# Two neighbouring column blocks in the two halves of TensorE's array, plain flips, and a reordered schedule

## The diff under test

Two neighbouring blocks of 512 columns are worked on at once: block 2n in the upper 64 rows of a PSUM bank, block 2n+1 in the lower 64, both over all k. A job now is such a pair and takes its units alternately from its two sides; gate and up of the SwiGLU are the two sides of a job `F`. The bank holds two results in place of two partial sums, so a turn is four plain transposes that fill 512 columns of PSUM, and there are 25 turns in place of 50. What follows a turn works on eight tiles of 64 tokens in place of four. In `ORDER`, `bu4` to `bu7` stand ahead of `fix0`, and the other small steps are placed anew. The last two units of the kernel come in quarters, in place of the last one.

```diff
-DEPTH_OF = {"q": KT, "g": KT, "b": HT, "l": HT, "a": HT, "o": KT, "G": KT, "U": KT, "d": FT}
-
-ORDER = ["kv", "u_turn", "b_turn", "q0:0-1", "bu0", "q0:1-2", "bu1", "q0:2-3", "bu2", "q0:3-4", "bu3", "tab0",
-         "q1:0-1", "turn q0", "q1:1-2", "past0", "q1:2-3", "tab1", "q1:3-4", "scan0 1-2",
-         "g0:0-1", "turn q1", "past1", "g0:1-2", "tab2", "scan0 2-4", "g0:2-3", "past2", "g0:3-4", "tab3", "scan0 4-5",
-         "g1:0-1", "turn g0", "past3", "g1:1-2", "scan0 5-8", "bias", "g1:2-3", "join0", "bu4", "g1:3-4", "bu5", "entry0",
-         "g2:0-1", "turn g1", "bu6", "tab4", "fix0 3-5", "g2:1-2", "bu7", "g2:2-3", "past4", "tab5", "fix0 5-8", "g2:3-4",
-         "g3:0-1", "turn g2", "past5", "tab6", "scan1 1-3", "g3:1-2", "g3:2-3", "past6", "tab7", "scan1 3-4", "g3:3-4",
-         "g4:0-1", "turn g3", "past7", "scores", "g4:1-2", "exps", "scan1 4-6", "g4:2-3", "probs", "scan1 6-8", "g4:3-4",
-         "join1", "values", "yb", "entry1", "g5:0-1", "turn g4", "skip", "g5:1-2", "fix1 3-5", "g5:2-3", "g5:3-4", "y0", "fix1 5-8",
-         "g6:0-1", "turn g5", "g6:1-4", "g7:0-1", "turn g6", "g7:1-2", "y1", "g7:2-4", "b0:0-1", "turn g7", "b0:1-2",
-         "b1:0-1", "turn b0", "b1:1-2", "b2:0-1", "turn b1", "b2:1-2", "b3:0-1", "turn b2",
-         "b3:1-2", "l0:0-1", "turn b3", "l0:1-2", "l1:0-1", "turn l0", "l1:1-2", "turn l1"]
-ORDER += chain([f"a{n}" for n in range(4)]) + ["turn a3"] + chain([f"o{n}" for n in range(4)]) + ["turn o3"]
-_ff = chain([f"{w}{n}" for n in range(DFF // NB) for w in ("G", "U")])
-ORDER += [_ff[0], "norm2"] + _ff[1:] + [f"turn U{DFF // NB - 1}"] + chain([f"d{n}" for n in range(4)]) + ["turn d3", "out"]
+DEPTH_OF = {"q": KT, "g": KT, "b": HT, "l": HT, "a": HT, "o": KT, "F": KT, "d": FT}
+FFN = DFF // NB
+
+ORDER = ["kv", "u_turn", "b_turn", "q0:0-1", "bu0", "bu1", "q0:1-2", "bu2", "bu3", "tab0", "q0:2-3", "past0", "tab1",
+         "scan0 1-3", "q0:3-4", "past1", "tab2", "g0:0-1", "turn q0", "scan0 3-5", "past2", "tab3", "g0:1-2", "past3",
+         "scan0 5-8", "bias", "g0:2-3", "bu4", "bu5", "join0", "g0:3-4", "bu6", "bu7", "tab4", "entry0",
+         "g1:0-1", "turn g0", "past4", "tab5", "fix0 3-5", "g1:1-2", "past5", "tab6", "fix0 5-8", "g1:2-3", "past6", "tab7",
+         "scan1 1-3", "g1:3-4", "past7", "scan1 3-5", "g2:0-1", "turn g1", "scan1 5-8", "g2:1-2", "join1", "entry1", "g2:2-3",
+         "fix1 3-5", "g2:3-4", "scores", "exps", "fix1 5-8", "g3:0-1", "turn g2", "probs", "g3:1-2", "values", "yb", "skip", "y0",
+         "g3:2-4", "b0:0-1", "turn g3", "y1", "b0:1-2", "b1:0-1", "turn b0", "b1:1-2", "l0:0-1", "turn b1", "l0:1-2"]
+ORDER += ["turn l0"] + chain(["a0", "a1"]) + ["turn a1"] + chain(["o0", "o1"]) + ["turn o1"]
+_ff = chain([f"F{n}" for n in range(FFN)])
+ORDER += [_ff[0], "norm2"] + _ff[1:] + [f"turn F{FFN - 1}"] + chain(["d0", "d1"]) + ["turn d1", "out"]
...
+        for _side in range(1 if _job == "kv" else 2):
+            INDEX[_job, _i, _side] = len(UNITS)
+            UNITS.append((_job, _i, _side))
...
-LENT = (2, 5, 8)
+LENT = (2, 5, 6)
 PLACES = [8 * i for i in range(FIRST)] + [174.5, 182.5, 190.5]
 GROWS = {}
-for _step, _ring, _slots in (("past7", 11, (5,)), ("scan1 4-6", 12, (16,)), ("g7:2-4", 13, (2, 14)), ("b0:1-2", 15, (15,)),
-                             ("turn o0", 16, (8,))):
+for _step, _ring, _slots in (("past7", 11, (5,)), ("scan1 5-8", 12, (16,)), ("b0:1-2", 13, (2, 14)), ("b1:1-2", 15, (15,)),
+                             ("turn o0", 16, (6,))):
...
-                if u < len(UNITS) - 1:
+                    sp.wait_ge(units_done, last_unit("g3"))
+                elif u >= FIRST and p == 6:
+
+                    sp.wait_ge(mrg_ready, 2)
+                unit = weights[name][i]
+                if u < len(UNITS) - 2:
                     sp.dma_start(ring[p][:, :], unit).then_inc(raw_here[p], 16)
-                else:
-
+                elif u == len(UNITS) - 1:
+
+                    before = weights[name][weight_unit(*UNITS[u - 1])[1]]
                     for j in range(UK):
                         part = slice(NB * j, NB * j + NB)
-                        sp.dma_start(ring[p][:, part], unit[:, part]).then_inc(last_here[j - 1] if j else raw_here[p], 16)
+                        sp.dma_start(ring[PLACE[u - 1]][:, part], before[:, part]
+                                     ).then_inc(last_here[0][j - 1] if j else raw_here[PLACE[u - 1]], 16)
+                        sp.dma_start(ring[p][:, part], unit[:, part]).then_inc(last_here[1][j - 1] if j else raw_here[p], 16)
...
                     elif job[0] in "od":
                         act.wait_ge(*turn_read(BLOCK[job]))
-                        run(sq[:, four, :], x1[:, four, :], ACT.Square).then_inc(sq_ready, 1)
+                        run(sq[:, 8 * n:8 * n + 8, :], x1[:, 8 * n:8 * n + 8, :], ACT.Square).then_inc(sq_ready, 1)
...
                     elif job[0] == "d":
-                        v.tensor_tensor(x1[:, four, :], x1[:, four, :], seen, ALU.add).then_inc(read_dve, 1)
+                        v.tensor_tensor(eight(x1, 8 * n), eight(x1, 8 * n), seen, ALU.add).then_inc(read_dve, 1)
                         dve.wait_ge(*turn_read(BLOCK[job]))
-                        mine(v.tensor_tensor(xo[:, four, :], x1[:, four, :], gain(2, 4 * n, 4), ALU.mult))
+                        mine(v.tensor_tensor(xo[:, 8 * n:8 * n + 8, :], x1[:, 8 * n:8 * n + 8, :], gain(2, 8 * n, 8), ALU.mult))
...
-                    u = INDEX[job, i]
-                    pe.wait_ge(*arrived(u))
-                    w = k_tiles(ring[PLACE[u]], NB)
+                    us = [INDEX[job, i, e] for e in range(2)]
+                    for u in us:
+                        pe.wait_ge(*arrived(u))
                     for j in range(UK):
-                        if u == len(UNITS) - 1 and j:
-                            pe.wait_ge(last_here[j - 1], 16)
                         k = UK * i + j
-                        rows = slice(64 * (k % 2), 64 * (k % 2) + 64)
-                        ins = mm(acc[nb % 2][rows, :], still[job[0]][:, k, :], w[:, j, :], start=k < 2, stop=k >= kt - 2)
-                    ins.then_inc(units_done, 1)
+                        for e, u in enumerate(us):
+                            if us[1] == len(UNITS) - 1 and j:
+                                pe.wait_ge(last_here[e][j - 1], 16)
+                            rows = slice(64 * e, 64 * e + 64)
+                            ins = mm(acc[nb % 2][rows, :], still[job[0]][:, k, :], k_tiles(ring[PLACE[u]], NB)[:, j, :],
+                                     start=k == 0, stop=k == kt - 1)
+                    ins.then_inc(units_done, 2)
 
             def add_squares(job):
 
                 n, last = int(job[1:]), job[0] == "d"
                 if n == 0:
                     take(2, var_ready, 3 if last else 2)
-                pe.wait_ge(sq_ready, (4 if last else 0) + n + 1)
-                return mm(side[2][:, 0:4 * TOK], ones[:, :],
-                          sq[:, 4 * n:4 * n + 4, :].rearrange("p k t -> p (k t)"), start=n == 0, stop=n == 3)
+                pe.wait_ge(sq_ready, (2 if last else 0) + n + 1)
+                for h in range(2):
+                    k0 = 8 * n + 4 * h
+                    ins = mm(side[2][:, 0:4 * TOK], ones[:, :], sq[:, k0:k0 + 4, :].rearrange("p k t -> p (k t)"),
+                             start=k0 == 0, stop=k0 == 12)
+                return ins
...
-                    pe.wait_ge(both_ready, 1)
+                    turned_into = turn[nb % 2][:, :].rearrange("p (e i t) -> p i e t", e=2, t=TOK)
                     for i in range(4):
-                        ins = mm(turn[nb % 2][:, TOK * i:TOK * i + TOK], g_sb[nb % 2][:, P * i:P * i + P], both[:, :],
-                                 start=True, stop=True)
+                        ins = flip(turned_into[:, i], g_sb[nb % 2][:, P * i:P * i + P], ident[:, :])
```

More of the change, by code:

```diff
@@ L87, with weight_unit @@
         continue
-    for _i in range(*map(int, _part.split("-"))) if _part else range(2 if _job == "kv" else DEPTH_OF[_job[0]] // UK):
-        INDEX[_job, _i] = len(UNITS)
-        UNITS.append((_job, _i))
     if _job != "kv":
         BLOCK.setdefault(_job, len(BLOCK))
-def unit_index(job, i):
-    return i if job == "kv" else int(job[1:]) * (DEPTH_OF[job[0]] // UK) + i
+    for _i in range(*map(int, _part.split("-"))) if _part else range(2 if _job == "kv" else DEPTH_OF[_job[0]] // UK):
+        for _side in range(1 if _job == "kv" else 2):
+            INDEX[_job, _i, _side] = len(UNITS)
+            UNITS.append((_job, _i, _side))
+def weight_unit(job, i, side):
+    if job == "kv":
+        return "k", i
+    per, n = DEPTH_OF[job[0]] // UK, int(job[1:])
+    if job[0] == "F":
+        return "GU"[side], n * per + i
+    return job[0], (2 * n + side) * per + i
 def last_unit(job):
-    return INDEX[job, DEPTH_OF[job[0]] // UK - 1] + 1
+    return INDEX[job, DEPTH_OF[job[0]] // UK - 1, 1] + 1
 FIRST = 14
-LENT = (2, 5, 8)
+LENT = (2, 5, 6)
```

(84 more changed lines are left out.)

## The program it belongs to

```python
h = rms_norm(x, norm1_g)
proj = h @ w_in                                   # u | q | k | v | gate_a | gate_b
y_a = s5_mixer(u, ...)                            # scan, gelu, z * sigmoid(z @ w_glu + b_glu)
y_b = sink_window_attention(q, k, v, sinks)
merged = gate_a * (y_a @ w_a) + gate_b * (y_b @ w_b)
x = x + merged @ w_o
h2 = rms_norm(x, norm2_g)
x = x + (silu(h2 @ w_gate) * (h2 @ w_up)) @ w_down  # w_gate, w_up 2048 x 5632, w_down 5632 x 2048
return rms_norm(x, normf_g)
```

## Where the time went without the edit

| | |
|---|---|
| time, median | 773.25 us |
| the profiled execution | 772.94 us |
| its span (slowest core) | 771.1 us |
| TensorE busy | 623.2 us (81%) |
| VectorE busy | 209.3 us (27%) |
| ScalarE busy | 122.0 us (16%) |
| GpSimd busy | 74.3 us (10%) |
| DMA | 236.66 MB, mean 307 GB/s |

### One profiled run, no edit

One profiled execution on the slowest core, in us unless ns is written; L12 is line 12 of the kernel. 1 busy time (PEld: TensorE's weight loads), 2 busy tenths in 40 slices (PEclk: granted clock), 3 DMA queues, 4 the chain that ended last, 5 costly groups with the idle time before them and its releaser, 6 DMA issues.

```text
span 771.1 us, 7944 instructions; the slowest of 8 cores (764.0 to 771.1 us)
## 1 busy us (share of the span) xinstructions
PE 623.2 (81%) x3299; PEld 284.8 (37%) x3299; DVE 209.3 (27%) x390; ACT 122.0 (16%) x209; POOL 74.3 (10%) x75
## 2 busy tenths in 40 slices
PE   8998989994979998999897767676767775666675
PEld 7876775542534443333332222222222221212121
DVE  4999940584897100100100000000000000000001
ACT  5333353140230101001200000000000000000001
POOL 0355226005014000000000000000000000000000
PEclk9999999996988887888799999999999999999998
DMA  7999927994999999999999999999999999999991
GB/s 205 293 286 289 319 71 214 259 338 157 284 336 349 339 327 343 345 341 343 329 344 344 348 325 340 345 347 336 335 336 343 345 341 320 343 344 344 338 316 72
DMA packets 53459, 236.66 MB, mean 307 GB/s; under 512 B 6800, under 2 KB 25360, under 8 KB 26544
## 3 DMA queue, kind: packets, MB, share of 16 engines
q1 hardware_dynamic: 52352, 233.85, 91.4%
q10 hardware_dynamic: 864, 1.72, 0.7%
q0 software_dynamic: 208, 0.59, 0.4%
HBM read 235.56 MB, written 0.52 MB: 306 GB/s over the span
## 4 chain that ended last, share of the span: by engine, by line
DMA 45%; PE 40%; SPq 6%; DVE 4%; issue 3%; ACT 1%; DVEq 0%
PE acc L976 27%; DMA ring<-w_d 17%; DMA ring<-w_U 17%; DMA ring<-w_G 9%; PE turn L1132 5%; SPq L349 4%; DMA xk<-x_t 1%; PE side L915 1%; PE side L1039 1%; PE side L1064 1%; PE side L1050 1%; DVE p_tmp L665 1%; DMA wk<-w_u 1%; PE side L1111 1%; SPq L363 1%
## 5 line engine op out<-in xcount | busy, mean ns | idle before, releaser
L976 PE MATMUL acc<-ring,xg 128*64 128x512 f32 x1024 | 253.2, 625 | 64.1 <-DMA ring<-w_U 32.3
L976 PEld LDWEIGHTS acc<-ring,xg 128*64 128x64 f32 x1024 | 68.0, 140 | 211.7 <-issue 133.7
L976 PE MATMUL acc<-ring,m_t 128*64 128x512 f32 x352 | 86.5, 615 | 43.2 <-DMA ring<-w_d 42.6
L1132 PEld LDWEIGHTS turn<-both,g_sb 128*128 128x128 f32 x400 | 51.5, 202 | 48.2 <-issue 36.4
L1132 PE MATMUL turn<-both,g_sb 128*128 128x64 f32 x400 | 58.6, 293 | 3.6 <-ACT g_sb L532 3.6
L976 PEld LDWEIGHTS acc<-ring,m_t 128*64 128x64 f32 x352 | 22.2, 138 | 104.8 <-DMA ring<-w_d 71.4
L532 ACT ACTIVATE g_sb<-acc,col 128x512 f32<-128x512 f32 x22 | 15.1, 687 | 193.9 <-PE acc L976 192.2
L532 ACT ACTIVATE g_sb<-acc 128x512 f32<-128x512 f32 x18 | 10.7, 597 | 192.4 <-PE acc L976 192.4
L880 DVE SCALAR_TENSOR_TENSOR s_c<-s_b,turn 128x256 f32<-128x256 f32 x11 | 4.6, 421 | 124.4 <-ACT s_b L611 124.4
L887 DVE TENSOR_TENSOR x<-x,turn 128x256 f32<-128x256 f32 x4 | 1.7, 420 | 132.2 <-PE turn L1132 132.2
L884 DVE TENSOR_TENSOR m_t<-s_c,turn 128x256 f32<-128x256 f32 x11 | 4.6, 422 | 116.7 <-PE turn L1132 116.7
(11 more groups left out here) (200 smaller groups left out, 576.9 us busy)
## 6 DMA issues: line engine op xcount, KB each, us to landing
ring<-w_G SPq DMA_DIRECT2D x44, 1024.0 KB, 34.4
ring<-w_U SPq DMA_DIRECT2D x44, 1024.0 KB, 33.5
ring<-w_d SPq DMA_DIRECT2D x43, 1024.0 KB, 34.1
ring<-w_g SPq DMA_DIRECT2D x32, 1024.0 KB, 9.9
ring<-w_o SPq DMA_DIRECT2D x16, 1024.0 KB, 28.8
wk<-w_u SPq DMA_DIRECT2D x16, 512.0 KB, 10.7
ring<-w_q SPq DMA_DIRECT2D x8, 1024.0 KB, 13.3
ring<-w_b SPq DMA_DIRECT2D x8, 1024.0 KB, 11.3
```

Of the source, the lines that this page charges most:

```text
L976: ins = mm(acc[nb % 2][rows, :], still[job[0]][:, k, :], w[:, j, :], start=k < 2, stop=k >= kt - 2)
L1132: ins = mm(turn[nb % 2][:, TOK * i:TOK * i + TOK], g_sb[nb % 2][:, P * i:P * i + P], both[:, :], start=True, stop=True)
```

## A guess before measuring

From about 200 us on the DMA of the weights was taken to bound the kernel. 773.25 - 9.9 (stall) + 1.5 (tail) gave 764.9, a little regained before 200 us gave 764 us, range 758 to 771.

## Measured

Run time went down by 0.97%.

With the change the kernel takes 767.31 us (median of 12 runs, 763.94 to 782.92) beside 772.8 us before in the same comparison. The ratio is 0.9903, with a 95% interval of 0.9881 to 0.9925: faster by 1.0%, about 7.5 us (5.8 to 9.2). Five of the 12 runs fell in a slower state of the chip and took 778.75 us or more, the other seven took 763.94 to 768.05 us, and the ratio is of such runs alone. The profiled execution took 767.38 us, with a span of 765.5 us on its slowest core, 5, against 771.1 us before on core 6.

A forecast was written before the change was run, and what follows sets the result against it.

The forecast's parts named there:

- The main cause: TensorE's 11.75 us wait for u_bd empties the DMA at 176 to 192 us; bu4 to bu7 ahead of fix0 regain up to 9.9 us.
- The turns: 25 turns fewer save 28 us of TensorE, nearly all where it waits for weights or has a full ring ahead; counted as nothing.
- a little regained: Compute-bound stretch before 200 us: fewer turns stand there, which takes the sum from 764.9 to 764 us.
- The tail: After the last weights: squares 0.71 us more, wider operations a few tenths, last pair landing together; growth of 1 to 2 us.
- the wider VectorE and ScalarE operations: In the tail after the last weights: they add a few tenths of a us.
- the last pair of units has to land together: At the end of the weights: part of the tail's growth of 1 to 2 us, without a size of its own.
- The way to the other side: TensorE waits for VectorE at past and probs steps, DMA lacks places later: about 790 us; slower by over 2% 0.04.

## Looking back

### Why the prediction was right, with one term of its sum missed

**The main cause was named and is shown.** The prediction said that the kernel is bound by its weight stream from about 200 us on, that TensorE's wait of 11.75 us for `u_bd` (the tile that GpSimd makes for the small step `bu7`, behind its share of the long step `fix0`) let the DMA run dry at 176 to 192 us, and that the steps `bu4` to `bu7` ahead of `fix0` would give back up to 9.9 us. The measured outcome, 1.0% faster (ratio 0.9903), comes from that. Moving `bu7` alone in the old kernel made it 11.0 us faster (0.9859); putting `bu7` back in the new one made it 11.6 us slower and left it at 1.0051 of the kernel before. In the traces the mean rate of the eight cores in 172 to 200 us rose from 206.5 to 339.9 GB/s, 3.74 MB or 11.0 us at 340 GB/s. The prediction counted only 176 to 192 us, on one core, hence 9.9. In 200 to 250 us, where the old stream was still recovering, another 1.1 us came back.

**The turns are worth next to nothing, as said.** A turn is the group of small matmuls that puts a finished block's columns on partitions; 25 turns fewer at 1.12 us each, 28 us of TensorE time, were counted as nothing. TensorE's busy time fell by more than that, 38.4 us, since the turns that are left are shorter too (0.67 us). The rate in 250 to 700 us stayed at 339 to 341 GB/s on every core. With the flips of each turn made three times over, 22.6 us more of TensorE work, the kernel took 1.8 us more, within the uncertainty of both runs. The Trainium skill, DMA: Bandwidth & Descriptors, section Bandwidth, gives each of two cores that stream from one HBM domain about half of it, roughly 358 GB/s; with all eight cores streaming, the traces show 340, 5% below.

**The term that failed: the stretch before 172 us.** The prediction expected "a little regained" there from fewer turns, 0.9 us in its sum. The stream lost 1.49 MB there, 4.4 us at 340 GB/s. In that stretch each transfer starts when TensorE counts a unit (1 MB of weights) as done. The new blocks stand side by side, so units are counted two at a time, behind both. The DMA then gets its work in bursts, with gaps between them. With this release alone in the old kernel (`bu7` already moved) the time rose by 3.7 us (1.0 to 6.3) and the DMA moved 1.1 MB less in 100 to 172 us. That release in pairs costs such a sum is shown there; that it is the main part of the loss in the new kernel is argued from the size, as no run released single units in the new kernel. Two waits of 1.2 us were added as well, since `bu1` and `bu3` follow `bu0` and `bu2` so closely that ScalarE's copy of the shared bank is not done. With these steps spread the waits went, the DMA moved 0.2 to 0.4 MB more and the kernel took 1.1 us less, which by its interval may be nothing. The two sizes add up to about the 1.49 MB, but too roughly to say that nothing else has a part. This give-back is the main reason why the change brought 7.5 us and `bu7` alone 11.0.

**The tail came out near the low end of what was said, with other parts.** The prediction put its growth at 1 to 2 us. At 700 us the stream is 7.7 us ahead, and the spans of the same executions are 6.5 us shorter in the mean of the eight cores, which leaves 1.2 us for the end. Behind the last matmul of the weights the slowest core's end grew by half a microsecond: from 758.46 + 3.68 = 762.14 us to the span's end at 771.1, 9.0 us; after, from 748.91 + 7.10 = 756.01 to 765.5, 9.5 us. The matmuls of the squares take 0.44 us more (1.15 for 0.71; the prediction had 0.71 more), the wider VectorE and ScalarE operations 0.5, and the shorter turn, which it did not count, gives 0.45 back. Ahead of the last matmul, TensorE has four units left at its last wait in place of two, 7.10 us of matmuls in place of 3.68. The prediction named this ("the last pair of units has to land together") without a size. The 3.4 us are not all an addition: on the slowest core the last bytes come until about 753.5 us, while those matmuls run. With the last four units in quarters the time was the same (0.9907), but the transfers were slower in that run, 260 GB/s, so what the four units cost by themselves stays open.

**The way to the other side came half true.** The prediction feared that TensorE would wait for VectorE for twice the stall that goes, and that the DMA would be short of places. Such a wait did appear, 15.4 us ahead of the turn of the gates' third pair of blocks (ScalarE's copy for it stood behind exponentials that waited for VectorE), longer than the one removed. It cost nothing, since the DMA share was 1.00 through it. In the old kernel a wait of 11.75 us, 45 us earlier, emptied the DMA. What would tell them apart is how many transfers are still to run: loads issued around the later stall landed 29.2 us after their issue, those of the gates ahead of it 11.8 us. No run tested this reading; that the one wait cost 11 us and the other nothing is what the rates show.

**The size.** 773.25 - 9.9 + 1.5 and a little regained gave 764; 0.9903 of 773.25 is 765.7. With the terms as the traces have them, 11.0 + 1.1 - 4.4 - 1.2 = 6.5 us, it would have been 766.8, inside the interval of the ratio (764.0 to 767.5). That the forecast came so near is in part luck: the stall gave 2.2 us more than was counted, which hid part of the 5.3 us by which the stretch ahead of it was missed.

### What to carry to other kernels

In a kernel bound by a weight stream, price a stall by the DMA share in and behind it, not by its length: 11.75 us in one place cost 11 us, 15.4 us some 45 us later cost none. When every engine follows one list in order, look for a small producer (here 0.6 us of GpSimd) queued behind a long step of the same engine. And count what a larger working unit does to the release of buffers: handing places back two at a time, behind the second, cost 3.7 us in the old kernel, while the 38.4 us of TensorE time that the change saved bought no time that a run shows. Without the early `bu7`, all the rest of the change left the kernel 0.5% slower than before.

### What the runs showed of the hardware that was not expected

The DMA keeps going for long after TensorE stops: with `bu7` put back behind `fix0` in the new kernel TensorE's stall of 9.9 us began at 174.16 us, and on that core the DMA share was 0.99 until 184 us, then 0.46 and 0.24. The price comes after the stall, while TensorE is busy again.

The end of the stream is drawn out. Core 2 of the kernel after:

```profile
740.00:745.00 5.00, 3.08 (x16) 1.09 (x14) 0.00 (x0) 0.00 (x0) 0.00 (x0) 1.00 0.72 245
745.00:750.00 5.00, 4.66 (x22) 1.55 (x18) 0.00 (x0) 0.30 (x1) 0.00 (x0) 1.00 0.08 32
```

A mean share of 0.08 over 16 engines is as much as one of them at work and the others done; the profile gives the mean alone, so that it is so is an estimate and not shown. The Trainium skill, DMA: Bandwidth & Descriptors, section "Why a DMA increments its semaphore by 16 and not by 1", says that the engines of one transfer finish independently and that only the full count means that all data is there. The thin end of the stream fits the first; no run here shows the count. On each of the eight cores TensorE runs 32 records, four units, in a row behind its last wait.

TensorE's granted clock fell in and after each of the long stalls, to 0.54 and 0.60 of full speed in 176 to 192 us of the kernel before and to 0.58 and 0.56 in 220 to 240 us of the kernel after, that is to its level of 1.2 GHz for most of these windows. In the windows next behind them, with TensorE at work again, it was 1.00.
